# Two transformer blocks on one core: row-norm statistics made in the stage that updates x, openings of three layers merged, and folded sums of squares

**Trace summary.** How to read it: one execution, slowest core, us unless ns; L and a number is a source line. 1 busy time by engine, 2 the same in 40 slices (tenths; PEclk the granted TensorE clock), 3 DMA queues, 4 the chain that set the end, 5 groups by cost and what they waited for, 6 DMA issues and landing times. The chain is left out here.

```text
span 3569.8 us, 54251 instructions
## 1 busy us (share of the span) xinstructions
PE 3279.2 (92%) x20662; PEld 2826.5 (79%) x20662; DVE 2130.2 (60%) x4031; ACT 1458.0 (41%) x2278; POOL 67.4 (2%) x86
## 2 busy tenths in 40 slices
PE   6987899999999988999999999699888999979897
PEld 4854799999888776999998888488646787867897
DVE  4523489875777735699775777524473433244553
ACT  3312454444555434444444555423343322233443
POOL 0000000000000000000000000000140000000000
PEclk7988999999999999999999999799997999979899
DMA  5475576556777644676657777432463332321453
GB/s 182 141 246 198 186 217 198 173 175 185 238 242 243 198 147 142 190 208 180 181 177 212 241 242 242 153 96 72 157 220 103 98 95 89 99 59 48 123 165 124
DMA packets 225064, 596.59 MB, mean 167 GB/s; under 512 B 27425, under 2 KB 97441, under 8 KB 224577
## 3 DMA queue, kind: packets, MB, share of 16 engines
q1 hardware_dynamic: 220656, 588.17, 53.5%
q10 hardware_dynamic: 4176, 5.29, 0.5%
HBM read 558.16 MB, written 35.19 MB: 166 GB/s over the span
## 5 line engine op out<-in xcount | busy, mean ns | idle before, releaser
L2532 PE MATMUL ps<-h_split,split_layer 128*128 128x256 f32 x6144 | 773.4, 285 | 11.0 <-DVE split_layer L2321 11.0
L2532 PEld LDWEIGHTS ps<-h_split,split_layer 128*128 128x128 f32 x6144 | 746.8, 192 | 14.3 <-DVE split_layer L2321 14.3
L2678 PE MATMUL ps<-split_layer,h_split 128*128 128x512 f32 x3072 | 702.3, 391 | 14.0 <-DVE h_split L2662 14.0
L2678 PEld LDWEIGHTS ps<-split_layer,h_split 128*128 128x128 f32 x3072 | 580.5, 189 | 135.4 <-DVE split_layer L2645 14.4
L804 PE MATMUL ps<-h_parts_ffn,split_ffn 128*128 128x512 f32 (+1 forms) x2112 | 381.7, 342 | 19.9 <-DVE h_parts_ffn L273 11.3
L804 PEld LDWEIGHTS ps<-h_parts_ffn,split_ffn 128*128 128x128 f32 x2112 | 331.5, 193 | 71.5 <-issue 22.8
L2321 DVE TENSOR_TENSOR split_layer<-ring,split_layer 128x1024 fp32r<-128x1024 f32 x256 | 311.6, 1219 | 79.6 <-ACT split_layer L2460 78.0
L2645 DVE TENSOR_TENSOR split_layer<-ring,split_layer 128x1024 fp32r<-128x1024 f32 x256 | 313.6, 1225 | 0.0
L746 DVE TENSOR_TENSOR split_ffn<-ring,split_ffn 128x1024 fp32r<-128x1024 f32 x132 | 161.1, 1224 | 254.8 <-ACT split_ffn L728 246.7
L2468 ACT ACTIVATE kept_layer<-ps 128x256 f32<-128x256 f32 x256 | 98.4, 384 | 459.5 <-PE ps L2532 459.5
L2627 ACT ACTIVATE split_layer<-ring 128x1024 fp32r<-128x1024 f32 x256 | 267.6, 1045 | 4.5 <-PEq L489 4.5
(11 more groups left out here) (591 smaller groups left out, 3768.3 us busy)
## 6 DMA issues: line engine op xcount, KB each, us to landing
ring<-in_experts SPq DMA_DIRECT2D x512, 512.0 KB, 3.9
ring<-in_mod SPq DMA_DIRECT2D x96, 512.0 KB, 4.6
ring<-in_ada SPq DMA_DIRECT2D x96, 512.0 KB, 4.5
ring<-in_ffn_in SPq DMA_DIRECT2D x88, 512.0 KB, 3.6
hidden_layer<-kept_layer SPq DMA_DIRECT2D x256, 128.0 KB, 2.1
x_sb<-hidden_layer SPq DMA_DIRECT2D x256, 128.0 KB, 3.8
ring<-in_ffn_out SPq DMA_DIRECT2D x44, 512.0 KB, 3.6
ring<-in_peer_q SPq DMA_DIRECT2D x32, 512.0 KB, 3.9
```

Source lines behind the costliest of these rows:

```text
L2532: ins = nc.tensor.matmul(ps[:, 4 + j % 2, 0:T], w[:, part, c], self.hsplit[:, moving, k, :], start=(k == 0 and n == 0), stop=(k == KT - 1 ...
L2678: ins = nc.tensor.matmul(ps[:, 2 * t + h, :], wsplit(j, a)[:, t * P:(t + 1) * P], w[:, b, h * 512:(h + 1) * 512], start=(j == 0 and n == 0 ...
```

**Old kernel.**

| | us |
|---|---|
| median of 3 runs | 3567.92 (3563.31 to 3568.19) |
| the profiled execution: its own time | 3571.57 |
| the profiled execution: its span | 3569.8 |
| TensorE busy | 3279.2 (92%) |
| VectorE busy | 2130.2 (60%) |
| ScalarE busy | 1458.0 (41%) |
| last update of x by the first expert layer ends | 1241.4 |
| first product of the latent attention starts | 1265.4 |
| last update of x by the second expert layer ends | 2268.7 |
| first product of the recurrent layer starts | 2304.3 |
| last product of `ffn_0` ends | 3144.1 |
| first product of the grouped attention starts | 3182.1 |

**Reference program.**

```python
def rmsnorm(x, w):
    xf = x.astype(jnp.float32)
    y = xf * lax.rsqrt(jnp.mean(xf * xf, axis=-1, keepdims=True) + EPS)
    return (y * w.astype(jnp.float32)).astype(x.dtype)

# first model, the end of a layer and the end of the model
x = x + g2 * peer_ffn(h, peer_w_q[layer], peer_sub_keys[layer], peer_u[layer], peer_v[layer])
...
return rmsnorm(x, final_norm)

# second model
def ada_params(cvec, w, b):
    return jnp.split(jax.nn.silu(cvec) @ w + b, 6, axis=-1)
...
h_lat = modulate(x, norm_g[l, 0], sh1, sc1)
h_ctx = modulate(ctx, norm_g[l, 0], csh1, csc1)
...
x = x + g1 * rmsnorm_2(y_lat, norm_g[l, 1])
x = x + g2 * rmsnorm_2(swiglu(modulate(x, norm_g[l, 2], sh2, sc2), ffn_w_in[l], ffn_w_out[l]), norm_g[l, 3])
```

**Change tried.**

1. `peer` (the expert layer) squares `x` pair by pair as it is updated, sums and takes the root at its end, so that the latent attention and the model's final norm find the spread root ready. The second `peer` also begins the load of the context.
2. The block ahead of the latent attention computes two modulation groups, and the attention's entry none. The block ahead of the recurrent layer scales `x` by the final norm at once, squares the result and the context, makes the statistics of the recurrent layer's own norm and computes modulation groups 4 and 5; the recurrent entry makes no statistics and hosts none.
3. `add_streamed` folds each pair of squared blocks into one, two pairs on GpSimd and two on VectorE, and TensorE sums 4 blocks, not 8. In `ffn_0` it also loads and spreads the modulation rows of the next layer; that layer's own block for it is gone, and its small tables and rotation move into the attention's first block.
4. A wait at the end of the heads of the recurrent layer (`end_aside`) is replaced by bookkeeping, and the output is stored in four quarters as they are finished, not as one transfer in a block of its own.

```diff
# add_streamed
+                if rows:
+                    self.rows_turn(pe, 2, 0, 48, 2)
                 if counted:
-                    for k in range(KT):
-                        if k % per == 0:
-                            pe.wait_ge(self.squared.sem, at[self.squared] + k // per + 1)
+                    for i in range(QUARTERS):
+                        if i < 2:
+                            pe.wait_ge(folded.sem, at[folded] + i + 1)
+                        else:
+                            pe.wait_ge(self.vector_folded.sem, vector_folded0 + i - 1)
                         for t in range(nt):
-                            ins = mm(ps[:, 4, t:t + 1], squares[:, k, t * P:(t + 1) * P], self.ones[:, 0:1],
-                                     start=(k == 0 and t == 0), stop=(k == KT - 1), skip_group_check=True)
-                        if jobs and k == KT // 2 - 1:
+                            ins = mm(ps[:, 4, t:t + 1], squares[:, i * per, t * P:(t + 1) * P], self.ones[:, 0:1],
+                                     start=(i == 0 and t == 0), stop=(i == QUARTERS - 1), skip_group_check=True)
+                        if jobs and i == 0:
                             self.aside_products(pe, 8, 8 * len(jobs))
...
+                        for i in range(QUARTERS):
+                            sp.wait_ge(summed.sem, at[summed] + i + 1)
+                            part = slice(i * per, (i + 1) * per)
+                            sp.dma_start(out[:, part, :], x[:, part, :]).then_inc(self.stored.sem, 16)
...
# peer, last block
+                s.activation(root[:, 0:1], self.ones[:, 0:1], ACT.Sqrt).then_inc(self.act_done.sem, 1)
+                for i in range(KT // 2):
+                    pair = slice(2 * i, 2 * i + 2)
+                    act.wait_ge(updated.sem, at[updated] + 2 * i + 2)
+                    s.activation(squares[:, pair, :], self.xT[:, pair, LAT], ACT.Square).then_inc(squared.sem, 1)
+                act.wait_ge(counted.sem, at[counted] + 1)
+                act.wait_ge(self.act_done.sem, self.act_done.up())
+                self.mean_root(root, ps[:, 0, 0:TT], D).then_inc(rooted.sem, 1)
...
# the block ahead of the recurrent layer
+        core.begin_aside([("ada_0", g, 1, 2) for g in range(4, 6)], (7, 0))
...
+                act.wait_ge(core.input_loaded.sem, core.input_loaded.n + 16)
+                for k in (0, KT // 2):
+                    nc.scalar.activation(squares[:, k:k + KT // 2, CTX], core.xT[:, k:k + KT // 2, CTX], ACT.Square
+                                         ).then_inc(squared.sem, 1)
+                for i in range(KT // 2):
+                    pair = slice(2 * i, 2 * i + 2)
+                    act.wait_ge(scaled.sem, at[scaled] + i + 1)
+                    nc.scalar.activation(squares[:, pair, LAT], xL[:, pair, :], ACT.Square).then_inc(squared.sem, 1)
...
+                core.fetch_group(sp, 0)
+                core.store_row(sp, 0)
+                core.fetch_group(sp, 1)
...
# recurrent
             entry = Entry(...
-                          ..., room, keep=True)
-            entry.host([("ada_0", g, 1, 2) for g in range(4, 6)])
+                          ..., room, keep=True, counted=True)
...
-        self.end_aside()
+        self.close_aside()
```

More of the change, by code:

```diff
@@ L863, in linear_normed, with add_streamed @@
         return total
-    def add_streamed(self, y, parts, total, counted=True, jobs=()):
+    def add_streamed(self, y, parts, total, counted=True, jobs=(), rows=None, out=None):
         nc, v, mm, ps = self.nc, self.nc.vector, self.nc.tensor.matmul, self.ps
@@ L877, in add_streamed @@
         per = KT // QUARTERS
-        at = {s: s.n for s in (scaled, summed, counts, inverted, rooted, widened, self.squared)}
+        folded = self.folded
+        at = {s: s.n for s in (scaled, summed, counts, inverted, rooted, widened, folded, self.squared)}
+        if rows:
+            rows_name, rows_out, rows_bias = rows
+            self.stage = flat(self.selT)[:, 0:3 * P].rearrange("p (a b) -> p a b", a=3)
         if jobs:
@@ L882, in add_streamed, with _ @@
         with self.block() as block:
+            if rows or out is not None:
+                @block.sync
+                def _(sp):
+                    if rows:
+                        self.rows_load(sp, rows_name, 2, 0, 48, rows_bias)
+                    if out is not None:
+                        for i in range(QUARTERS):
+                            sp.wait_ge(summed.sem, at[summed] + i + 1)
+                            part = slice(i * per, (i + 1) * per)
+                            sp.dma_start(out[:, part, :], x[:, part, :]).then_inc(self.stored.sem, 16)
+                        sp.wait_ge(self.stored.sem, 16 * QUARTERS)
             @block.tensor
@@ L925, in _ @@
                 if counted:
+                    for i in range(2, QUARTERS):
+                        dve.wait_ge(self.squared.sem, at[self.squared] + i + 1)
+                        v.tensor_tensor(squares[:, i * per, :], squares[:, i * per, :], squares[:, i * per + 1, :], ALU.add
+                                        ).then_inc(self.vector_folded.sem, 1)
+                if rows:
+                    self.rows_add(dve, rows_out, 2, 0, 48, 2)
+                if counted:
                     dve.wait_ge(rooted.sem, at[rooted] + 2)
                     v.reciprocal(root[:, 1, :], root[:, 1, :]).then_inc(inverted.sem, 1)
+            if counted:
+                @block.gpsimd
+                def _(pool):
+                    for i in range(2):
+                        pool.wait_ge(self.squared.sem, at[self.squared] + i + 1)
+                        nc.gpsimd.tensor_tensor(squares[:, i * per, :], squares[:, i * per, :], squares[:, i * per + 1, :],
+                                                ALU.add).then_inc(folded.sem, 1)
             @block.scalar
             def _(act):
+                nc.scalar.activation(warm, self.ones[:, 0:1], ACT.Sqrt)
                 act.wait_ge(counts.sem, at[counts] + 1)
@@ L2249, in divide, with peer @@
             self.aside(block, 4)
-    def peer(self, name, subkeys, gate_col, gain, scale, shift, hosted=()):
+    def peer(self, name, subkeys, gate_col, gain, scale, shift, hosted=(), then=None):
         nc, ps = self.nc, self.ps
@@ L2688, in peer, with _ @@
         moved, columns_done = self.a, self.b
+        squares, root = gflat[:, 0:KT * T].rearrange("p (k t) -> p k t", k=KT), gflat[:, KT * T:KT * T + TT]
+        updated, squared, folded, late = self.x_updated, self.squared, self.folded, self.vector_folded
+        counted, rooted, inverted, widened = self.entry_counted, self.rooted, self.inverted, self.widened
+        at = {x: x.n for x in (updated, squared, folded, late, counted, rooted, inverted, widened)}
         with self.block() as block:
+            if then is not None:
+                @block.sync
+                def _(sp):
+                    sp.wait_ge(columns_done.sem, columns_done.n + KT // 2)
+                    sp.dma_start(spare, then).then_inc(self.input_loaded.sem, 16)
+            @block.gpsimd
+            def _(pool):
+                pool.wait_ge(squared.sem, at[squared] + 2)
+                nc.gpsimd.tensor_tensor(squares[:, 0:2, :], squares[:, 0:2, :], squares[:, 2:4, :], ALU.add
+                                        ).then_inc(folded.sem, 1)
             @block.scalar
@@ L2702, in _ @@
                     v.scalar_tensor_tensor(x, ps[:, 4 + m // 2, m % 2 * T:(m % 2 + 1) * T], gate_col[:, m:m + 1], x,
-                                           ALU.mult, ALU.add)
+                                           ALU.mult, ALU.add).then_inc(updated.sem, 1)
+                dve.wait_ge(squared.sem, at[squared] + 4)
+                v.tensor_tensor(squares[:, 4:6, :], squares[:, 4:6, :], squares[:, 6:8, :], ALU.add
+                                ).then_inc(late.sem, 1)
+                dve.wait_ge(rooted.sem, at[rooted] + 1)
+                v.reciprocal(root, root).then_inc(inverted.sem, 1)
             @block.tensor
@@ L2714, in _ @@
                         ins.then_inc(columns_done.sem, 1)
+                for k in (0, 1, 4, 5):
+                    if k == 0:
+                        pe.wait_ge(folded.sem, at[folded] + 1)
+                    if k == 4:
+                        pe.wait_ge(late.sem, at[late] + 1)
+                    for t in range(TT):
+                        ins = nc.tensor.matmul(ps[:, 0, t:t + 1], squares[:, k, t * P:(t + 1) * P], self.ones[:, 0:1],
+                                               start=(k == 0 and t == 0), stop=(k == 5), skip_group_check=True)
+                ins.then_inc(counted.sem, 1)
+                pe.wait_ge(inverted.sem, at[inverted] + 1)
+                self.widen_root(ps[:, 6, :], root, TT).then_inc(widened.sem, 1)
+        updated.up(KT)
+        squared.up(KT // 2)
+        for x in (folded, late, counted, rooted, inverted, widened):
+            x.up()
         moved.up(2), columns_done.up(KT // 2)
```

(96 more changed lines are left out.)

30 lines of the change are left out of this document (20 added, 10 removed).

**Effect.** The kernel now needs 0.67% less time.

| | before | changed |
|---|---|---|
| median (lowest to highest), us | 3567.92 (3563.31 to 3568.19) | 3541.64 (3541.55 to 3544.28) |
| span of the profiled execution, us | 3569.8 | 3542.6 |
| TensorE busy, us | 3279.2 | 3268.6 |
| GpSimd busy, us | 67.4 | 84.9 |

The ratio of the times is 0.9933, with a 95% interval of 0.991 to 0.9955: 26 us faster, where 36 had been forecast (3532 us, range 3519 to 3547).

A forecast was written before the change was run, and what follows sets the result against it. TensorE, 92% busy, was taken to stand idle behind serial chains at the openings, so their savings come off the end. The terms were summed to 37 us, giving 3532 us, range 3519 to 3547 us.

The forecast's parts named there:

- recurrent opening: Recurrent layer's opening: scaling at once and groups streaming beside the statistics put the first product near 2291, 13 us less.
- latent opening: Latent attention's opening of 24 us: tail grows by 4.5 us, second group's weights still pass the ring; 2.5 us counted.
- removed wait: The wait taken out by the change: 1 us less.
- Folded sums behind `ffn_0`: Behind `ffn_0`: half the matmuls and one fold cut TensorE's sums after the last square from 8.2 to about 2.5 us.
- Behind the recurrent layer: After the recurrent layer, where a modulation group stands between the sums: the same fold gives an estimated 3.5 us.
- behind the grouped attention: After grouped attention: the same fold gives 2 us.
- The block behind `ffn_0` that only loaded and spread the next layer's modulation rows: Block from about 3171.2 to 3178.2 goes away, its rows loaded under the additions: 7 us.
- The output: End of the kernel: stored in quarters, not one transfer issued 5.2 us before the span's end: 2.3 us less.
- The strongest way to the other side: Late transfers in merged blocks and slow GpSimd folds cost both openings 12 us each: near 3580 us; slower chance 0.01.

**Why the prediction was partly right.**

The main cause of the measured outcome, 26 us less: chains of waits between layers were shortened, and of that the largest part, 9.8 us in the first profile and 7 to 10 us over five, is the opening of the recurrent layer, because modulation groups 4 and 5 (small products that stand in the ring of weights ahead of the layer's own) pass through the ring beside the statistics of the norm. The evidence is one kernel that keeps the early statistics but computes both groups in the recurrent layer's entry again: it took 3555.5 us where the changed kernel took 3543.3 on the same chip, and 41.8 us from the expert layer's last copies to the first product, against 31.6. Next come the block for modulation rows that is gone behind `ffn_0` (7.2 us), the folded sums (1.4 and 4.0 us behind the grouped attention and `ffn_0`, 3.2 to 3.7 behind the recurrent layer) and the output in quarters (2.5 us).

The direction and most terms of the prediction were right; its sum of 37 us was 10 too high. The 10 us are mainly three: the recurrent opening (3.2 short), the latent opening (3.7 short, the one step that failed) and 2.9 us given back elsewhere. The removed wait and the latent opening had been given sizes without a sum behind them. Point by point:

- **Recurrent opening, 13 us forecast, 9.8 measured.** The mechanism was right, and the first weights were in time. The expert layer's tail was to grow by 4.5 us and grew by 5.9 (11.48 us from its copies to the next block, 5.55 before): TensorE sums four blocks there, 16 recorded matmuls, in 3.58 us at a granted clock of 0.50. At 1.00, in three other kernels with the same tail, they took 1.99 us and the tail 9.9, which is 4.4 us more than before; the forecast fits the higher clock. The first product had been put at 2291 and came at 2295.07, in a trace that is 0.6 us late at the copies; so 1.4 us of that miss are the tail and 2.1 us the block behind it and the layer's entry, 19.5 us together. In five profiles with this opening the stretch is 31.0 to 34.0 us, so its gain is 7 to 10 us. The spread is the clock too: the block ahead of the layer lasts 15.2 and 15.8 us where its sums of squares ran at the higher clock, and 18.2 to 18.6 us where they ran at 0.50.
- **Latent opening, 2.5 us forecast, 1.2 lost in the first profile, about nothing over five (28.5 to 30.4 us against 29.2).** This step failed: that the shorter entry would outweigh the longer tail. The entry got 5.2 us shorter (9.8 to 4.5), the block ahead of it 0.5 longer and the tail 5.9 longer. It is also a matter of the clock: where the tail's sums ran at 1.00 (2.00 us, tail 9.9 us, two profiles) the stretch took 28.5 and 28.8 us, a gain of 0.4 to 0.7; where they ran at about 0.50 (three profiles) it took 29.8 to 30.4. Before, two chains ended together: the root was spread at 1261.64, and the weights' first copy started at 1261.39 after waiting for its transfer. Taking the norm out of that entry could give next to nothing alone. With the statistics kept in the tail and group 1 back in the entry, the stretch took 34.8 us. So merging the groups gave back 4 to 5 us where the tail ran at the same clock, and the tail took them.

The kernel before, where the first copy of weights waits for its transfer:

```profile
1257.60 2.46 SPq L535 DMA_DIRECT2D ring<-in_mla_in  x4
...
1261.39 1.06 ACT L2847 ACTIVATE projection_split_layer<-ring 128x1024 fp32r<-128x1024 f32 x1 [0.22 <-DMA ring<-in_mla_in]
```

The changed kernel, where the sums of the tail are followed by a block whose end is set by group 1's weights; behind its rows the same sums in the second profile of the same kernel, at 1.00:

```profile
1242.09 3.57 PE L2803 MATMUL ps<-small,routes_layer 128*128 128x1 f32 x16 [2.46 <-POOL routes_layer L2750]
...
1255.70 3.13 PE L1157 MATMUL ps<-ring,padded_condition_layer 128*32 128x512 f32 x8 [2.44 <-DMA ring<-in_ada]
...
1259.02 1.07 PE L1157 MATMUL ps<-ring,padded_condition_layer 128*32 128x512 f32 x4 [0.19 <-DMA ring<-in_ada]
...
1260.26 1.05 PE L1157 MATMUL ps<-ring,padded_condition_layer 128*32 128x512 f32 x4 [0.17 <-DMA ring<-in_ada]
```

```profile
1239.12 2.00 PE L2803 MATMUL ps<-small,routes_layer 128*128 128x1 f32 x16 [2.46 <-POOL routes_layer L2750]
```

- **Folded sums behind `ffn_0`, 5.7 us forecast, 4.0 measured.** The mechanism was right, the size off. Two things were missed. GpSimd's folds hold up VectorE's additions: one took 2.29 us instead of 1.22, which moves the last square by 1.1 us. And TensorE's sums run on to 3.2 us behind the last square, not 2.5, because they start late: 5.28 us of them stand behind GpSimd's second fold. From the first root's reciprocal in this addition to the second there were 21.12 us before and 17.17 after; with the sums of 8 blocks put back it was 21.13 us, and with VectorE alone folding 17.51, so that split is no better.
- **Behind the recurrent layer, 3.5 us forecast, 3.7 measured; behind the grouped attention, 2 and 1.4.** Right in size for the first, 0.6 us too much for the second. The first depends on the granted clock: the last 32 sums took 4.00 us in the kernel with the unfolded sums put back and 6.99 in the kernel before. At like clocks the stretch was 3.7 us shorter with folds at the lower (23.96 to 20.26 us) and 3.2 at the higher (21.73 to 18.56).
- **The block behind `ffn_0` that only loaded and spread the next layer's modulation rows, 7 us forecast, 7.2 measured.** Right, and the same in every profile without that block (6.32 to 6.35 us from the reciprocal of the root to the next layer's first product, 13.50 before).
- **The output, 2.3 us forecast, 2.5 measured.** Right. **The removed wait, 1 us forecast:** the stretch that holds it got 2.2 us shorter, but with the openings put back and the wait still removed it was only 0.6 us shorter than before (426.78 us). No run removes the wait alone, so its worth stays open.
- **Not in the sum: 2.9 us given back** in the stretches behind the shorter sums (1.6, 0.4 and 0.9 us). For the first the trace shows where: at the opening of `ffn_0` the granted clock was lower when the matmuls began to run in a row, after 1.84 us of idle time in both kernels. The windows (start and end, length, busy time with the count, granted clock, DMA share, GB/s), changed and before, at the same place of the program:

```profile
2767.00:2773.00 6.00, 6.00 (x19) 0.72 0.59 175
```

```profile
2782.20:2788.20 6.00, 6.00 (x26) 1.00 0.59 175
```

TensorE is busy all of both windows and records 19 matmuls in one and 26 in the other; seven at 6.00 / 26 = 0.23 us are the 1.6 us. The changed kernel's second profile has the same 393.5 us (391.9 before). But the loss does not come with the shorter sums as such: two kernels with shorter sums, one with group 1 back in the latent entry and one that folds on VectorE alone, took 392.1 and 391.8 us, and the one with the unfolded sums put back took 393.2. With group 1 back in the latent entry, at the same place of the program:

```profile
2771.85:2777.85 6.00, 5.93 (x26) 1.00 0.61 174
```

In these two kernels the stretch of sums before it was also faster (18.6 and 18.5 us, not 20.3), so together the two stretches gained 5.2 and 5.5 us over the kernel before, and 2.1 in the changed kernel. Why the clock fell at one place in one kernel and at another in the next stays open. The other two stretches differ by 1.9 us or less over all profiles (139.9 to 140.5 and 224.8 to 226.7 us), and no run explains them.

The strongest way to the other side, late transfers and slow folds that cost 12 us in each opening, did not come; transfers did bound the latent opening, but at no loss to speak of.

**What to carry to other kernels.**

Where weights pass a ring in a fixed order, ask what stands in it ahead of a layer's first unit: a norm made early gains nothing if the first product then waits 8 us for its weights, and the small groups in between are to be moved under the statistics first. Count a chain's new tail by the recorded matmuls, two here for each call at float32, and at both clocks: the same 16 took 3.6 us at 0.50 and 2.0 at 1.00, which decided here whether the latent opening lost or gained. Where the clock differs between two traces, compare the stretches that ran at like clocks. And when two chains end within 0.3 us of each other, as in the latent opening, put the gain of shortening one of them at zero.

**What the hardware showed.**

GpSimd and VectorE held each other up when both read two tensors in SBUF. GpSimd's fold of 128x512 took 1.27 us where no such addition ran beside it and 2.23 us beside the additions of `x`; an addition of 1024 elements took 1.22 us alone and 2.29 us beside a fold. The changed kernel's two kinds of fold on GpSimd:

```profile
L971 POOL TENSOR_TENSOR room_ffn<-room_ffn x2: 2228/2232/2237, 3140.9 to 3143.2; 128x512 f32<-128x512 f32 x2
```

```profile
L2750 POOL TENSOR_TENSOR routes_layer<-routes_layer x2: 1266/1268/1269, 1240.8 to 2268.5; 128x512 f32<-128x512 f32 x2
```

The times fit taking turns by whole instructions: the fold issued at 3140.91 stands behind an addition that began at 3140.80 and runs to 3142.01, so it would end near 3142.01 + 1.27 = 3143.28 at the latest, and the trace has it end at 3143.15. The Trainium skill states this in "SBUF — State Buffer", section "Who interferes with whom": only the port pair that VectorE and GpSimd share contends, it is held for a whole instruction, and a tensor_tensor with both inputs in SBUF contends with GpSimd's reads. The trace agrees, with 1.22 against 2.29 us; and the multiplications of 1024 elements that read one operand from PSUM (L946) kept their 1.21 us.

The same sums of squares took very different times by the granted clock alone: the 16 in the block ahead of the recurrent layer took 2.17 us in one profile of the changed kernel, 0.89 granted, and 3.58 us with the same instructions in the kernel that only differs in the latent opening, 0.50 granted, the lower of TensorE's two levels, 1.2 GHz. The whole block took 15.2 and 18.5 us. Of these 3.4 us 1.4 are the sums, 0.9 the products behind them (1.06 and 1.93 us) and 0.9 the matmuls that spread the roots (1.16 and 2.08 us); no wait for weights stands behind the sums in either trace.
